# Differential attention: the scaling of the normalised outputs on GpSimd, behind its power

## What was changed

The four scaling operations of each turn move from VectorE's `scale` slice to GpSimd, right behind the power that gives their factors. The slice stays in the planner's list with a cost of 0.0 and issues nothing.

```diff
-    COST = {"coef": 0.6, "low": 0.7, "high": 0.7, "squares": 1.0, "scale": 0.8}
+    COST = {"coef": 0.6, "low": 0.7, "high": 0.7, "squares": 1.0, "scale": 0.0}
...
                 pool.tensor_tensor(out=rstd(n), in0=rstd(n), in1=mhalf[:], op=ALU.pow).then_inc(d_pow, 1)
+                pool.wait_ge(d_pow, n + 1)
+                for t in range(4):
+                    pool.tensor_scalar(out=onb[n % 2][:, t, :], in0=osv[n % 2][:, t, 0, 0:128], scalar1=rstd(n)[:, t:t + 1],
+                                       scalar2=None, op0=ALU.mult).then_inc(d_on, 1)
...
-            def normalise(n):
-                dve.wait_ge(d_pow, n + 1)
-                for t in range(4):
-                    dve.tensor_scalar(out=onb[n % 2][:, t, :], in0=osv[n % 2][:, t, 0, 0:128], scalar1=rstd(n)[:, t:t + 1],
-                                      scalar2=None, op0=ALU.mult).then_inc(d_on, 1)
...
-                    if kind == "scale":
-                        normalise(n)
```

## The program it belongs to

```python
def rmsnorm(x, g):
    return x * lax.rsqrt(jnp.mean(x * x, axis=-1, keepdims=True) + NORM_EPS) * g

def diff_causal_attention(q, k, v, lam):          # over 128-query blocks
    s = einsum(q, k) * scale                      # two maps m = 0, 1
    p = softmax(where(mask, s, -inf))
    return einsum(p[:, :, 0] - lam * p[:, :, 1], v)

od = diff_causal_attention(qd, kd, vd, lam)
od = rmsnorm(od, dnorm_g.reshape(Hd, DIFF_V_DIM)) * (1.0 - lam_init)
y_d = od.reshape(B_, S_, DIFF_WIDTH) * jax.nn.silu(z_d)
```

## Baseline

| | |
|---|---|
| time, median of 3 runs | 1,411.57 us (1,407.86 to 1,416.22) |
| the profiled execution: time, and span of its slowest core | 1,407.86 us, 1,406.3 us |
| spans of the 8 cores | 1,399.0 to 1,406.3 us |
| granted TensorE clock, mean over the span | 0.981 to 0.984 |
| busy: PE, ACT, DVE, POOL | 91%, 67%, 52%, 22% |

### Its profile

How to read it: one execution, slowest core, us unless ns; L and a number is a source line. 1 busy time by engine, 2 the same in 40 slices (tenths; PEclk the granted TensorE clock), 3 DMA queues, 4 the chain that set the end, 5 groups by cost and what they waited for, 6 DMA issues and landing times. The chain is left out here.

```text
span 1406.3 us, 48665 instructions; the slowest of 8 cores (1399.0 to 1406.3 us)
## 1 busy us (share of the span) xinstructions
PE 1281.9 (91%) x18336; PEld 866.8 (62%) x18336; DVE 725.5 (52%) x2127; ACT 945.4 (67%) x1586; POOL 313.9 (22%) x464
## 2 busy tenths in 40 slices
PE   3899799999689999899998999899988999999997
PEld 1455355555367887687876788777774444444443
DVE  3555278877454333644326433454324666666664
ACT  3554389988358888688876888778985545454442
POOL 6643078899400000100001000010012000000000
PEclk9999799999899999999999999999999999999999
DMA  9962000033000000100002000030034233344323
GB/s 196 237 176 76 1 2 2 2 32 32 1 2 3 3 4 10 18 11 3 4 10 25 4 3 3 3 33 3 3 33 73 64 105 124 131 151 134 107 75 105
DMA packets 72640, 70.55 MB, mean 50 GB/s; under 512 B 30304, under 2 KB 64224, under 8 KB 72416
## 3 DMA queue, kind: packets, MB, share of 16 engines
q1 hardware_dynamic: 39136, 52.34, 11.8%
q0 software_dynamic: 33280, 15.10, 9.0%
HBM read 65.75 MB, written 16.78 MB: 59 GB/s over the span
## 5 line engine op out<-in xcount | busy, mean ns | idle before, releaser
L1302 ACT ACTIVATE pt<-psw 128x1024 bf16<-128x1024 f32 (+1 forms) x544 | 530.9, 1001 | 116.7 <-PE psw L1206 97.9
L1221 PE MATMUL psw<-V,pt 64*128 64x129 bf16 x8448 | 358.4, 218 | 16.8 <-DVE osb L1340 3.2
L1221 PEld LDWEIGHTS psw<-V,pt 64*128 64x128 bf16 x8448 | 293.8, 95 | 57.8 <-issue 54.5
L1153 PE MATMUL psw<-hT,shared 64*128 64x512 bf16 x1392 | 269.3, 375 | 19.9 <-DVE ydT L1329 9.0
L1206 PE MATMUL psw<-qd,shared 64*128 64x256 bf16 (+1 forms) x2176 | 217.9, 267 | 6.3 <-DVE ydT L1329 1.9
L1110 POOL TENSOR_TENSOR dsm<-dsm,dmhalf 128x4 f32<-128x4 f32 x32 | 32.7, 1021 | 647.0 <-DVE dsm L1372 647.0
L1206 PEld LDWEIGHTS psw<-qd,shared 64*128 64x128 bf16 x2176 | 117.0, 94 | 56.9 <-issue 14.7
L1156 PE MATMUL psw<-shared,hT 64*128 64x128 bf16 x1856 | 136.2, 216 | 0.3
L372 PE MATMUL psw<-hT,wm_bf 128*128 128x512 bf16 x512 | 124.8, 387 | 7.8 <-ACT shared L650 2.7
L1567 PE MATMUL psw<-hT,shared 128*128 128x512 bf16 x496 | 118.4, 383 | 0.0
L1156 PEld LDWEIGHTS psw<-shared,hT 64*128 64x128 bf16 x1856 | 110.2, 94 | 0.5 <-issue 0.5
(11 more groups left out here) (219 smaller groups left out, 2068.6 us busy)
## 6 DMA issues: line engine op xcount, KB each, us to landing
hT<-x SPq DMA_DIRECT2D x32, 512.0 KB, 6.0
out<-hT SPq DMA_DIRECT2D x31, 512.0 KB, 3.3
shared<-w_in POOLq DMA_DIRECT2D x24, 256.0 KB, 4.5
kT<-x SPq DMA_DIRECT2D x9, 512.0 KB, 6.0
zs<-x SPq DMA_DIRECT2D x8, 512.0 KB, 5.8
scr<-x SPq DMA_DIRECT2D x8, 512.0 KB, 7.1
vc<-x SPq DMA_DIRECT2D x7, 512.0 KB, 6.8
shared<-w_kv POOLq DMA_DIRECT2D x8, 256.0 KB, 9.8
```

What stands on the lines that cost most here:

```text
L1153: return pe.matmul(o[:], lhsT=wd[r, c, :], rhs=hT[r, c, b * 512:(b + 1) * 512], start=start, stop=stop, skip_group_check=True)
L1221: x = pe.matmul(ps[4 + m][:, 129 * t:129 * (t + 1)], lhsT=ptb[u % NP][r, m, at:at + 128], rhs=V1b[h % 2][r, 2 * kp + i, :], start=not seco ...
L1302: act.activation(out=ptb[s % NP][:, :, 0:w], in_=pair(s)[:, :, 0:w], func=AF.Exp).then_inc(d_exp, 1)
```

## Expected

TensorE was taken to bound the attention stage; 4 to 6 us of its evacuation waits return, less up to 1 us at the last turn: 1,411.6 less about 5 is 1,406.5 us, range 1,399 to 1,414 us.

## Timing with the edit

Change in run time: +0.68%.

| | before | after |
|---|---|---|
| time, median of 13 runs each | 1,411.57 us | 1,421.80 us |
| ratio, with its 95% interval | | 1.0068 (1.0052 to 1.0083) |
| the profiled execution: time, span of its slowest core | 1,407.86 us, 1,406.3 us | 1,420.47 us, 1,418.8 us |
| spans of the 8 cores | 1,399.0 to 1,406.3 us | 1,408.3 to 1,418.8 us |

The ratio leaves out the runs in which one die was disturbed. The change cost about 9.6 us (0.68% of 1,411.57), where 5 us of gain were forecast.

What follows compares the result with a forecast made beforehand.

Steps and rivals of the forecast that it cites:

- TensorE sets the pace, VectorE counts only where TensorE stands for it: Attention stage, 400 to 1,080 us: TensorE busy 631 of 680 us, VectorE 285; VectorE's time counts only where TensorE waits.
- The extra latency is hidden, except in the last turn: Scaling on GpSimd: transposes read its result at least 11 iterations after the turn's last unit, hiding 0.3 us of added latency.
- 0.3 us of extra latency: Each turn's scaling on GpSimd: one operation estimated at 0.33 us, 1.3 us a turn, result later by 0.3 us.
- A third to a half of the 12.2 us of late evacuations come back: TensorE's waits behind lines 1329 and 1340, blamed on slices ahead in VectorE's queue: 4 to 6 us expected back.
- Up to 1 us at the last turn: Last turn, where TensorE already waited 2.8 us for the scaling: a loss of up to 1 us, taken off the gain.
- The planner will put some VectorE slices earlier: Slice planner, charging nothing for the scaling, moves some VectorE slices earlier; TensorE's order stays; no size given.
- The way to the other side, 1,419 us by GpSimd and VectorE slowing each other: Shared SBUF tiles, and earlier slices landing before evacuations and masks: 0.25 us more a turn, 8 us; slower given 0.08.

## Looking back

### Why the prediction was wrong

The main cause of the measured outcome: at each of the three head boundaries two turns are scaled directly ahead of VectorE's taking over new outputs into the same buffer. There GpSimd's four scalings (2.35 us, where VectorE's took 1.06) free the buffer 1.3 us later, VectorE stood for it six times (18.2 us), and TensorE, which needs VectorE to empty the PSUM bank, stood behind VectorE (3.2 us of such waits before, 7.8 after on core 3). In the last turn TensorE waits for the scaling itself, 1.5 us longer. With these six turns and the last one put back on VectorE the kernel took 1,412.25 us, 0.9991 of before (0.9976 to 1.0006); with these six alone on GpSimd it took 1,423.24 us, 1.0068 (1.0046 to 1.0090), as much as the whole loss, though 3.1 of the 10.0 us that its attention stage grew by were stand-stills of another kind (the last section); and with VectorE made late by its own doubled or tripled scaling in these six turns it lost 0.35% (0.05 to 0.65) and 0.93% (0.58 to 1.28).

Point by point:

- **"TensorE sets the pace, VectorE counts only where TensorE stands for it": held.** VectorE was rid of 29.7 us of scaling and of 19.4 us in which it had stood for GpSimd's power, and it brought nothing.
- **"The extra latency is hidden, except in the last turn": this step failed.** It looked at one reader of the scaled outputs, the transposes, at least 11 iterations later. The scaling has a second customer: its end frees the buffer. In most turns that customer comes late too, but at the start of a head the turns are short (a turn of 3 units follows one of 31), and the planner lets the scaling through one iteration ahead of the take-over at these six turns, 3 to 36 iterations ahead at the others. The wait stood in the code in plain sight.
- **"0.3 us of extra latency": a mis-sized term.** The price of one scaling on GpSimd was drawn as a line between a 128x4 and a 128x1024 operation, 0.33 us; it measured 0.60 us, so the extra latency was 1.3 us, not 0.3.
- **"A third to a half of the 12.2 us of late evacuations come back": failed.** These were TensorE's waits for VectorE to empty PSUM banks: 9.0 us behind the projections' evacuations (line 1329) and 3.2 us behind the take-over (line 1340), put down to VectorE's slices ahead of them. With 25 turns on GpSimd and no boundary lost they measured 9.4 and 3.4. The queue ahead of them was not the scaling. The timeline of before shows it at a wait of 1.93 us (VectorE's operations, and the TensorE operation that waited):

```profile
570.06 0.16 DVE L1372 SCALAR_TENSOR_TENSOR dsm<-dsm 128x4 f32<-128x4 f32 x1
570.17 0.69 DVE L1325 CAST V<-psw 128x512 bf16<-128x512 f32 x1
570.77 0.68 DVE L1329 SCALAR_TENSOR_TENSOR ydT<-cstt,psw 128x512 bf16<-128x512 f32 x1
571.52 1.07 DVE L1378 TENSOR_SCALAR odn<-osb,dsm 128x128 bf16<-128x128 f32 x4
...
571.60 0.61 PE L1153 MATMUL psw<-hT,shared 64*128 64x512 bf16 x4 [1.93 <-DVE ydT L1329]
```

  The evacuations (1325, 1329) run directly behind the sums (1372), and the scaling (1378) only comes after them. Combine and squares, which stay on VectorE, were ahead; after the change the same wait was again 1.93 us. In the trace of before this holds for three of the 12 waits, 5.8 of the 9.0 us; ahead of the other nine VectorE had stood idle up to the evacuation or to the mask before it, and in none had it scaled within 6 us. Of the seven waits behind the take-over one, of 0.33 us, has the scaling directly ahead. So of the 12.2 us hardly more than 0.3 could come back. A row of 3.2 us, behind line 1321, was overlooked in the sum; it measured 2.9 after.
- **"Up to 1 us at the last turn": the place was right, the size small.** TensorE's wait there went from 2.8 to 4.3 us, 1.5 us.
- **"The planner will put some VectorE slices earlier": no effect.** Worked out with both costs, the plan gives every coef, low, high and squares the same iteration; only the slot of the scaling itself moves, in seven turns, and it issues nothing now.
- **The way to the other side, 1,419 us by GpSimd and VectorE slowing each other:** its time came near the measured 1,421.80 us, its mechanism did not show. VectorE's operations on the shared tiles grew by 2 and 4 ns and never ran beside the scaling, one scaling a core was held up by 0.24 us, and 25 of 32 turns on GpSimd cost nothing. That the times met was chance.

### What to carry to other kernels

Ask of work that is moved to a slower, idle engine not only who reads its result but who waits for its end to reuse the buffer, and look for the tightest of these places, not the typical one: here 7 of 32 turns made the whole loss, six by the buffer and the last by its reader. And before a gain is booked for a lighter engine, look in the timeline at what stood ahead of each late operation in its queue: it may not be the work that leaves. Where latency at a few places is suspected, doubling a harmless operation there on the old engine tells lateness from the new engine's side effects in one run.

### What the runs showed of the hardware that was not expected

- GpSimd's scaling of 128x128 float32 to bfloat16 by a factor from a tile took 0.60 us, 2.35 us for four in a row; VectorE's took a median of 0.28 us. Size alone, from the rows of other GpSimd operations, had given 0.33 us.
- A GpSimd scaling that began 0.05 us behind the start of a VectorE mask with two inputs in SBUF took 0.84 us instead of 0.60, once on each core; the mask was not longer.
- TensorE stands still in the middle of a group of values matmuls, behind no semaphore that the profile shows, nearly always at two places of the stage, near 925 and 1,055 us (core 3 after: three of 14 matmuls, 1.63 us of nothing, then the other 11). GpSimd issues the loads of the cross-attention's weights shortly before each; core 3 after issued four from 921.27 us and four from 1,049.65. At the first place the wait was 0.65 us before (mean of eight cores, those over 0.3 us), 1.5 us after, 3.2 us with only the six turns on GpSimd and up to 5.7 us on one core. It is part of why the third boundary, and that run, lost more than the buffer's lateness explains. The DMA rows show what TensorE stood for, its next instructions. The seven traces have 83 such waits of over 0.5 us (all cores, 400 to 1,090 us), and every one ended 1.2 to 1.6 us behind the end of a 16 KB transfer of the instruction queue. These transfers come every 5.6 us (median), one for about 257 instructions of TensorE; the 83 came a median of 10.0 us behind the one before, each with hundreds of packets of the software queue, GpSimd's loads, in the 4 us ahead of it (at least 275). That the loads hold the instructions up is argued from this coincidence; no run without them was made.
